# Raw tokens of the second half kept where their normalised form comes later, with VectorE and ScalarE following the arrival of x

## What was changed

The second half's raw blocks are written into `hT[:, kc, 512:1024]`, the place that takes their normalised form afterwards, and the waits of VectorE and ScalarE for the last `k0` go. The step `norm1` is split in `raw1` (the raw blocks: two on ScalarE, two on VectorE), `square1` (ScalarE) and `fold1` (VectorE, three or four instructions, needs the square), and these, the `hs0` blocks and the `k0` evictions stand in a new order. TensorE's own order of matmuls is the same, and so is the amount of work of every engine.

```diff
@@ -105,17 +105,35 @@
             if p < 3:
                 yield ("warm", 8)
         yield ("rstd0",)
+        yield ("k0", 0)
+        yield ("hs0", 0, 4)
+        yield ("k0", 1)
+        yield ("raw1", 0)
+        yield ("square1", 0)
+        yield ("hs0", 4, 6)
+        yield ("k0", 2)
+        yield ("raw1", 1)
+        yield ("square1", 1)
+        yield ("hs0", 6, 9)
+        yield ("k0", 3)
+        yield ("raw1", 2)
+        yield ("hs0", 9, 12)
         for g in range(4):
-            yield ("k0", g)
-        yield ("hs0", 0, 10)
-        for p in range(4):
-            yield ("norm1", p)
-            for g in range(4):
-                if p < 3:
-                    yield ("k1", g, p)
+            yield ("k1", g, 0)
+        yield ("fold1", 0)
+        for g in range(4):
+            yield ("k1", g, 1)
+        yield ("raw1", 3)
+        yield ("square1", 2)
+        yield ("hs0", 12, 16)
+        for g in range(4):
+            yield ("k1", g, 2)
+        yield ("fold1", 1)
+        yield ("square1", 3)
         for g in range(4):
             yield ("k1", g, 3)
-        yield ("hs0", 10, 16)
+        yield ("fold1", 2)
+        yield ("fold1", 3)
         for p in range(4):
             for lb in (1, 2, 3):
                 yield ("v", lb, p)
@@ -357,6 +375,10 @@
         def raw(kc):
             return view("AR", kc * 1024 if kc < 8 else 16384 + (kc - 8) * 1024, 512, BF16)
 
+        def raw_of(s, kc):
+
+            return hT[:, kc, 512:1024] if s else raw(kc)
+
         def x_of(xoff, w, kc, n=1):
             return view("OT", xoff + kc * w * 4, w * n, F32)
 
@@ -491,7 +513,7 @@
                             pe.wait_ge(raw_act, 4 + 2 * (step[2] + 1))
                             pe.wait_ge(raw_dve, 12 + 2 * (step[2] + 1))
                         part((kind, g), "all", 512, first, 16 if kind == "k0" else first + 4, 16,
-                             lambda kc, n=n: (stat(n, kc), raw(kc)))
+                             lambda kc, n=n: (stat(n, kc), raw_of(kind == "k1", kc)))
                         LAST[n] = (now, FULL[(kind, g)])
                     elif kind == "rstd1":
                         b = take("all", "norm1")
@@ -710,27 +732,27 @@
             for tt in range(2):
                 for step in steps(tt):
                     kind = step[0]
-                    if kind in ("norm0", "norm1"):
+                    if kind in ("norm0", "raw1"):
                         p = step[1]
-                        first, x_in, xoff, n_raw = (0, x0_in, 0, 1) if kind == "norm0" else (4, x1_in, 32768, 2)
+                        half, x_in, xoff, n_raw = (0, x0_in, 0, 1) if kind == "norm0" else (1, x1_in, 32768, 2)
                         if kind == "norm0" and p == 0:
                             act.wait_ge(ng_in, 16)
-                        if kind == "norm1" and p == 0:
-                            act.wait_ge(*FULL[("k0", 3)])
                         act.wait_ge(x_in[p], 16)
                         for k in range(n_raw):
                             kc = 4 * p + k
-                            act.activation(out=raw(kc), in_=x_of(xoff, 512, kc), func=AF.Copy,
+                            act.activation(out=raw_of(half, kc), in_=x_of(xoff, 512, kc), func=AF.Copy,
                                            scale=smc("ng", kc)).then_inc(raw_act, 1)
+                    if kind in ("norm0", "square1"):
+                        p = step[1]
                         if kind == "norm0" and p >= 2:
                             act.wait_ge(summed0, p - 1)
-                        elif kind == "norm1" and p == 0:
+                        elif kind == "square1" and p == 0:
                             act.wait_ge(summed0, 3)
-                        elif kind == "norm1" and p == 1:
+                        elif kind == "square1" and p == 1:
                             act.wait_ge(*FULL["norm0"])
-                        elif kind == "norm1":
+                        elif kind == "square1":
                             act.wait_ge(folded, 3 + p)
-                        act.activation(out=sq_of(p, 512), in_=x_of(xoff, 512, 4 * p, 4),
+                        act.activation(out=sq_of(p, 512), in_=x_of(0 if kind == "norm0" else 32768, 512, 4 * p, 4),
                                        func=AF.Square).then_inc(squared, 1)
                     elif kind in ("rstd0", "rstd1"):
                         nm, rs = ("norm0", RS0) if kind == "rstd0" else ("norm1", RS1)
@@ -915,10 +937,10 @@
                 ins = dve.memset(BLK[:, j, 32 * j:32 * j + 32], 1.0)
             ins.then_inc(ones_set, 1)
 
-            def scale_raw(xoff, p, n_act):
+            def scale_raw(half, xoff, p, n_act):
                 for k in range(n_act, 4):
                     kc = 4 * p + k
-                    dve.tensor_scalar(out=raw(kc), in0=x_of(xoff, 512, kc), scalar1=smc("ng", kc), scalar2=None,
+                    dve.tensor_scalar(out=raw_of(half, kc), in0=x_of(xoff, 512, kc), scalar1=smc("ng", kc), scalar2=None,
                                       op0=ALU.mult).then_inc(raw_dve, 1)
 
             def scale_h(dst, xoff, w, rs, gain, k0, k1, ready):
@@ -957,7 +979,7 @@
                         if p == 0:
                             dve.wait_ge(ng_in, 16)
                         dve.wait_ge(x0_in[p], 16)
-                        scale_raw(0, p, 1)
+                        scale_raw(0, 0, p, 1)
                         sq = sq_of(p, 512)
                         dve.wait_ge(squared, p + 1)
                         dve.tensor_tensor(out=sq[:, 0:1024], in0=sq[:, 0:1024], in1=sq[:, 1024:2048],
@@ -973,12 +995,12 @@
                                           op=ALU.mult).then_inc(evict[b], 1)
                     elif kind == "hs0":
                         scale_h(lambda kc: hT[:, kc, 0:512], 0, 512, RS0, "ng", step[1], step[2], hs0)
-                    elif kind == "norm1":
+                    elif kind == "raw1":
                         p = step[1]
-                        if p == 0:
-                            dve.wait_ge(*FULL[("k0", 3)])
                         dve.wait_ge(x1_in[p], 16)
-                        scale_raw(32768, p, 2)
+                        scale_raw(1, 32768, p, 2)
+                    elif kind == "fold1":
+                        p = step[1]
                         dve.wait_ge(squared, 5 + p)
                         if p > 0:
                             dve.wait_ge(folded, 4 + p)
```

## The computation

```python
def rmsnorm(x, gain):
    xf = x.astype(jnp.float32)
    xf = xf * lax.rsqrt(jnp.mean(xf * xf, axis=-1, keepdims=True) + EPS)
    return (xf * gain.astype(jnp.float32)).astype(x.dtype)

def reference(x, mem, norm_gain, mem_norm_gain, w_in, ...):
    for l in range(DEPTH):
        h = rmsnorm(x, norm_gain[l])
        proj = h @ w_in[l]                                   # (B,S,N_IN), D_MODEL = 2048
        (q_a, k_a, v_a, z_a, u_b, v_b, z_b, q_c, z_c, gates) = jnp.split(proj, split_idx, axis=-1)
        ...                                                  # three branches, merge gates, w_out
        x = x + merged @ w_out[l]
    return rmsnorm(x, final_gain)
```

## The kernel as it stood

| | before |
|---|---|
| median time | 2735.28 us (2731.86 to 2739.7) |
| the profiled execution's own time | 2735.3 us |
| its span, slowest core | 2733.8 us |
| spans of the 8 cores | 2725.3 to 2733.8 us |
| TensorE (PE) matmul busy | 2669.3 us, 98% of the span |
| VectorE (DVE) busy | 820.7 us, 30% |
| ScalarE (ACT) busy | 624.9 us, 23% |
| mean granted TensorE clock, that core | 0.992 |
| waits of TensorE over 0.5 us in the first 200 us | 8.4 (VectorE's raw blocks, line 921), 4.2, 2.5, 0.8 us |

### Its profile

How to read it: one execution, slowest core, us unless ns; L and a number is a source line. 1 busy time by engine, 2 the same in 40 slices (tenths; PEclk the granted TensorE clock), 3 DMA queues, 4 the chain that set the end, 5 groups by cost and what they waited for, 6 DMA issues and landing times.

```text
span 2733.8 us, 34710 instructions; the slowest of 8 cores (2725.3 to 2733.8 us)
## 1 busy us (share of the span) xinstructions
PE 2669.3 (98%) x12845; PEld 1245.7 (46%) x12845; DVE 820.7 (30%) x1405; ACT 624.9 (23%) x1189; POOL 257.0 (9%) x413
## 2 busy tenths in 40 slices
PE   7999999999999999999999999999999999999997
PEld 3444554444444444444444445444444444444443
DVE  6330563132622122222450008604153112222224
ACT  3221443243111111010121125424311111011112
POOL 1000221100000000000000002210000000000000
PEclk8999999999999999999999999999999999999998
DMA  9745876435455554444996444443544444444474
GB/s 220 150 76 88 138 129 126 78 70 88 75 106 107 106 108 77 77 76 79 260 236 119 77 75 96 101 75 69 96 70 71 77 77 75 80 78 77 78 194 145
DMA packets 81875, 287.00 MB, mean 105 GB/s; under 512 B 9136, under 2 KB 9520, under 8 KB 80432
## 3 DMA queue, kind: packets, MB, share of 16 engines
q0 software_dynamic: 55440, 201.74, 44.8%
q1 hardware_dynamic: 26272, 83.05, 10.0%
HBM read 469.57 MB, written 16.91 MB: 178 GB/s over the span
## 4 chain that ended last, share of the span: by engine, by line
PE 92%; DMA 3%; DVE 2%; issue 1%; ACT 1%; POOL 0%; DVEq 0%; SPq 0%; ACTq 0%; POOLq 0%
PE ps L457 88%; DMA GN<-row 2%; PE ps L613 1%; PE ps L595 1%; DMA row<-IV 1%; DMA OT<-xs 1%; PE ps L633 0%; PE ps L643 0%; PE ps L603 0%; POOL GN L1253 0%; DVE OT L1223 0%; PE ps L666 0%; DVE IV L1069 0%; DVE hT L926 0%; ACT HX L898 0%
## 5 line engine op out<-in xcount | busy, mean ns | idle before, releaser
L457 PE MATMUL ps<-hT,RG 128*128 128x512 bf16 (+1 forms) x7296 | 1630.5, 379 | 3.5 <-ACT AR L852 1.9
L457 PEld LDWEIGHTS ps<-hT,RG 128*128 128x128 bf16 x7296 | 710.8, 98 | 828.3 <-issue 7.1
L457 PE MATMUL ps<-OT,RG 128*128 128x512 bf16 x2048 | 458.3, 379 | 0.0
L1235 POOL DMA_DIRECT2D RG<-wall x384 | 205.0, 537 | 2253.9 <-PE ps L457 2189.3
L1168 DVE TENSOR_TENSOR GN<-ps,GN 128x512 f32<-128x512 f32 x192 | 132.7, 691 | 833.7 <-PE ps L457 830.5
L881 ACT ACTIVATE GN<-ps 128x512 f32<-128x512 f32 x192 | 114.0, 596 | 896.2 <-PE ps L457 896.1
L457 PEld LDWEIGHTS ps<-OT,RG 128*128 128x128 bf16 x2048 | 200.2, 98 | 240.7
L457 PE MATMUL ps<-RG,AR 128*128 128x512 bf16 x1056 | 228.4, 379 | 0.7 <-DVE AR L1175 0.7
L457 PE MATMUL ps<-RG,hT 128*128 128x512 bf16 x1008 | 225.3, 381 | 0.0
L1039 DVE SCALAR_TENSOR_TENSOR AR<-OT 128x384 bf16<-128x384 f32 (+1 forms) x192 | 113.4, 618 | 271.2 <-ACT OT L820 270.2
L457 PEld LDWEIGHTS ps<-RG,AR 128*128 128x128 bf16 x1056 | 103.2, 98 | 125.6 <-issue 1.7
(11 more groups left out here) (145 smaller groups left out, 1115.8 us busy)
## 6 DMA issues: line engine op xcount, KB each, us to landing
RG<-wall POOLq DMA_DIRECT2D x384, 512.0 KB, 6.1
GN<-row SPq DMA_DIRECT2D x32, 512.0 KB, 5.1
OT<-xr SPq DMA_DIRECT2D x16, 1024.0 KB, 16.5
y<-OT SPq DMA_DIRECT2D x32, 512.0 KB, 3.4
OT<-xs SPq DMA_DIRECT2D x8, 1024.0 KB, 10.9
HX<-xr SPq DMA_DIRECT2D x16, 512.0 KB, 6.3
OT<-xt SPq DMA_DIRECT2D x16, 512.0 KB, 21.2
OT<-xh SPq DMA_DIRECT2D x4, 512.0 KB, 7.5
```

The source lines that it names most:

```text
L457: ins = pe.matmul(psb(b, n), lhsT=lhsT, rhs=rhs, start=(i == 0), stop=(i == total - 1))
L1235: pool.dma_start(out=RG[:, n % NSLOT, :], in_=wall[row * 128:(row + 1) * 128, :]).then_inc(landed[n % NSLOT], 16)
```

## Measured

Change in run time: -0.21%.

| | before | after |
|---|---|---|
| median time | 2735.6 us (19 runs) | 2730.64 us (2725.09 to 2735.74, 19 runs) |
| ratio | | 0.9979, 95% interval 0.9971 to 0.9986 |
| the profiled execution's own time | 2735.3 us | 2729.83 us |
| its span, slowest core | 2733.8 us | 2728.3 us |
| spans of the 8 cores | 2725.3 to 2733.8 us | 2712.2 to 2728.3 us |

What follows compares the result with a forecast made beforehand. The prediction took TensorE to bound the kernel: removing its pause would alone give 11 us, but VectorE's folds, ending near 58, cut the gain at rstd1 to 7.4 us, or 5 if the clock fell; forecast 2728 us, range 2722.5 to 2734.5.

Steps and rivals of the forecast that it cites:

- TensorE's pause of 8.36 us in front of the second key projection would go: Between k0 and k1 on TensorE: k1 follows k0 at 38.1 us and ends near 51.9; alone worth 11 us.
- the 2.6 us of half clock behind it: In k1's 64 matmuls: they took 16.55 us against 13.98 for k0, 2.6 us more, at half clock.
- nothing waits for k0: Second half's raw blocks on VectorE and ScalarE: once written in hT, they need not wait for k0.
- The path would then turn to VectorE's folds, which end near 58 us: VectorE from 41.3 us: raw pairs 1.8, hs0 blocks 4.7, folds 10.2, together 16.7 us, ending near 58.
- 7.4 was forecast: At rstd1 on TensorE: start near 58 instead of 65.4 us, a gain of 7.4 us.
- TensorE would wait only for the folds, about 3.3 us: In front of rstd1: TensorE is there at 54.5 us and waits about 3.3 us for the fold's end.
- weights that land late: Slower case: with VectorE's waits for x they stall TensorE over 16 us together, about 2745 us; slower had chance 0.05.
- The clock might just escape the fall: TensorE's shorter wait before rstd1: clock may stay full; if it falls, about 2.6 us are given back and 5 remain.
- What is won would be kept to the end: Behind rstd1: the path goes on as before, bound by matmuls, and keeps the gain.

## Looking back

### Why the prediction was right, and what it missed

The forecast was 2728 us against 2735.3 before, 7.3 us less; measured were 2730.64 us and a ratio of 0.9979, which is 5.7 us less (4 to 8). Direction and range held. Step by step:

- **TensorE's pause of 8.36 us in front of the second key projection would go, with the 2.6 us of half clock behind it.** It did on every core: 0 to 1.8 us were left in front of the projection and 0 to 1.4 us within it, and the 64 matmuls ran at full clock. This is the main cause of the gain, and VectorE's new order made it; the new place won nothing by itself, and added to the order. With the new place and the old order the kernel won nothing (ratio 1.0007, 0.9996 to 1.0018), and the pause was 8.36 us again, 8.53 on one core, since ten normalised blocks (6.70 us) still stood in front of VectorE's first raw pair, although on core 4 ScalarE wrote its raw blocks at 34.8 us already. With the new order and the old place the pause shrank to 1.74 us on seven cores and 2.73 on one; one and the same point of TensorE's work near 150 us (the start of the halo norm's sum matmul) came 2.3 us earlier than before, against 4.1 us with the whole change. The forecast ascribed the freedom to the place ("nothing waits for k0"), which was half of the story.
- **The path would then turn to VectorE's folds, which end near 58 us.** On the four cores where x lands early (SyncE issues its second half at 27.3 to 28.5 us) they ended at 58.1 to 59.0 us, as summed, and the sum rstd1 started 6.7 to 7.8 us earlier than on the same cores before, where 7.4 was forecast. (A fold is two instructions for the first part of x and three for the others.) On the four where x lands late (30.5 us or later) the folds ended at 61.6 to 63.2 us, and rstd1 won 3.8, 3.1, 1.4 and -0.3 us. This is the term that was mis-sized: the arrival of x was read from one core, the slowest of before, where the third part landed at 41.3 us. On six of the eight cores before it landed at 44.4 to 46.9 us, but nothing showed there, because TensorE's pause was 8.36 us on all eight whatever x did. Now VectorE waits for x in front of blocks that it could have made, 4.2 to 6.0 us on late cores.
- **TensorE would wait only for the folds, about 3.3 us (3.5 by the forecast's own 58 less 54.5).** It waited first for the weights of the value projection, 2.3 to 6.6 us on all eight cores; GpSimd issues them when the third part of x has landed. Before, TensorE came 6 to 12 us later and never met them. The forecast named weights that land late only as the way to a slower kernel, not as a term of the sum. The wait for the folds was 1.3 to 2.6 us, on three cores. The two overlap: on early cores the missing term cost next to nothing, since the folds would have held TensorE there anyway, and that the sum came out there without it is luck. With the weights' wait taken away (the constants' loads issued later) the folds' wait was 4.5 to 5.0 us on seven cores and late cores gained nothing; with the folds made early alone late cores gained 0.9 us at the point near 150 us; with both, that point came 6.5 us earlier on late cores than after the change, and the kernel reached a ratio of 0.9946 (0.9924 to 0.9967), from two executions.
- **The clock might just escape the fall, because the new wait is shorter than the 3.4 us for which it had stayed full in the old pause; if not, 2.6 us would be given back.** It escaped on one core of eight. On core 6 it fell in the microsecond from 54 after a wait of only 2.36 us, and 12 matmuls took 4.44 us and not 2.75; that cost nothing, since the folds ended only at 58.13 us and rstd1 followed at 58.34. On core 0 it fell just behind rstd1, after two waits of 2.48 and 1.98 us. There the cost is seen from rstd1 to the point near 150 us: 89.8 us on core 0, 88.1 us on core 2, where the clock stayed full, and 88.1 on core 0 before. So a fall cost 0 to 1.7 us, not 2.6.
- **What is won would be kept to the end.** It was. At the point near 150 us the gain was 4.1 us in the mean of the eight cores (153.8 to 149.7, one execution each); at the end it was 5.7 us by the times (4 to 8) and 5.8 us by the mean span of the eight cores (2728.5 to 2722.7). In the two profiled executions TensorE's waits behind that point were some 3 us shorter after the change (20.7 us in the mean of the cores against 23.9), all of it in waits for VectorE's writes of OT (9.2 against 12.6 us), far behind the change. No experiment touched these, so where the difference between 4.1 and 5.8 comes from is left open.

With the constants' loads issued later, TensorE waited 5.02 us for the folds on the slowest core; its granted clock was 1.00 in the first part of that wait and 0.50 (1.2 of 2.4 GHz) behind it. The Trainium skill, "TensorE: Matmul & The Clock Gate", Part 1, section "What's actually happening", says: "the default state is throttled, and activity releases the throttle." The traces agree.

1.0 MB of constants issued by SyncE delayed weights issued by GpSimd: the first of the value projection's weights landed 10.8 to 15.3 us after its issue, and 5.4 to 7.7 us with the constants' loads moved, and the wait of 2.3 to 6.6 us in front of the value projection was gone on all eight cores. The Trainium skill, "DMA: Bandwidth & Descriptors", section "Issuing engines are not separate DMA queues", says that transfers started by different engines run on the same 16 DMA engines and interleave. The runs agree.

### What to carry to other kernels

A wait that is the same to the hundredth on all cores (8.36 us here) points to an engine's own order, and it hides whatever arrives meanwhile. Before it is removed, look on every core at when each load lands that the work behind it needs, not on the slowest core alone: here the third part of x landed at 41.0 to 46.9 us by core, while the ten normalised blocks took 6.7 us on every core. In an engine's order a wait for a load belongs behind the work that is ready, not in front of it: with six more normalised blocks in front of the first raw pair and the folds made earlier, early cores won another 3.4 us. When taking one wait away brings nothing, see whether another of the same length took its place: two level limits showed here only in the run that removed both (6.5 us earlier on late cores, against 1.1 later and 0.9 earlier with one edit alone).

### What the runs showed that was not expected

The length of a wait did not decide alone whether the clock fell. Granted clock by microsecond on core 6 after the change, whose TensorE waited from 51.71 to 54.07 us (stretch and length, busy time of PE, PEld, DVE, ACT, POOL, granted clock, DMA share, GB/s):

```profile
52.00:53.00 1.00, 0.00 (x0) 0.00 (x0) 0.90 (x2) 0.62 (x1) 0.53 (x1) 1.00 0.96 152
53.00:54.00 1.00, 0.00 (x0) 0.00 (x0) 0.90 (x2) 1.00 (x1) 0.00 (x0) 1.00 1.09 184
54.00:55.00 1.00, 0.93 (x3) 0.38 (x4) 0.90 (x2) 0.29 (x1) 0.00 (x0) 0.70 1.05 160
55.00:56.00 1.00, 1.00 (x4) 0.43 (x3) 0.90 (x2) 0.00 (x0) 0.00 (x0) 0.50 1.03 168
```

It fell when TensorE was at work again, and on core 2 a wait of 2.29 us, 0.07 us shorter, left it at 1.00 throughout. Core 0 shows the same lateness: at work again from 58.49 us, its clock was 1.00 from 58 to 59, 0.72 from 59 to 60 and 0.50 in the two microseconds after.

```profile
58.00:59.00 1.00, 0.51 (x2) 0.31 (x3) 0.34 (x1) 0.00 (x0) 0.00 (x0) 1.00 1.04 155
59.00:60.00 1.00, 1.00 (x4) 0.35 (x3) 0.00 (x0) 0.32 (x1) 0.00 (x0) 0.72 0.99 166
60.00:61.00 1.00, 1.00 (x4) 0.30 (x2) 0.53 (x1) 0.37 (x1) 0.00 (x0) 0.50 1.08 192
```

And the order of arrival is not a property of a core: the second half of x was issued before 29 us on cores 0 and 6 before, and on cores 0, 2, 5 and 6 after the change. SyncE issues it when the third weight load has landed, so it follows how fast the first weights land; why they land later on some cores was not tested.
